# Reordering work in four hand-overs of a two-layer hybrid attention and mixture-of-experts kernel

**Trace summary.** The page is one execution under the profiler, slowest core; times in us unless marked ns, Lnnn a source line. Parts: engine busy times, 40 slices in busy tenths (PEclk is TensorE's granted clock), DMA queues, the critical chain, the costliest instruction groups (busy, mean ns, idle before and its releaser), DMA issues.

```text
span 1250.4 us, 19119 instructions
## 1 busy us (share of the span) xinstructions
PE 1124.9 (90%) x7645; PEld 952.1 (76%) x7645; DVE 684.7 (55%) x1445; ACT 430.6 (34%) x927; POOL 176.0 (14%) x228
## 2 busy tenths in 40 slices
PE   3889999999899899999849999999999989999970
PEld 1667778897787689999737677888999768999960
DVE  1434565545376656666663336655447665666663
ACT  2432345622323423333232233554233342322221
POOL 0011140000020121111031113100002112111103
PEclk9999999999999999999969999999999999999995
DMA  9798882247736459999557899122643644999934
GB/s 318 237 246 220 235 279 69 68 140 258 247 135 235 152 170 344 374 377 371 169 169 208 223 223 275 52 68 73 195 155 104 254 151 166 342 373 376 377 103 169
DMA packets 135178, 272.01 MB, mean 218 GB/s; under 512 B 7152, under 2 KB 89232, under 8 KB 126896
## 3 DMA queue, kind: packets, MB, share of 16 engines
q1 hardware_dynamic: 118992, 219.13, 50.8%
q0 software_dynamic: 15488, 50.01, 14.3%
q10 hardware_dynamic: 608, 1.62, 0.4%
HBM read 248.71 MB, written 22.02 MB: 217 GB/s over the span
## 4 chain that ended last, share of the span: by engine, by line
PE 78%; DVE 8%; DMA 7%; ACT 2%; issue 2%; POOL 2%; SPq 0%; DVEq 0%; ACTq 0%; POOLq 0%
PE ps L1114 18%; PE ps L775 15%; PE ps L904 14%; PE ps L1154 6%; PE ps L1036 5%; PE ps L1051 4%; DMA ring<-in_w_in 4%; PE ps L664 3%; DMA ring<-in_ada_w 2%; PE ps L1106 2%; PE ps L848 2%; PE ps L888 1%; PE ps L870 1%; DMA arena<-scratch_ys,slot_i 1%; PE ps L1161 1%
## 5 line engine op out<-in xcount | busy, mean ns | idle before, releaser
L556 DVE TENSOR_TENSOR w_lo<-ring,w_hi 128x512 fp32r<-128x512 f32 x128 | 87.9, 691 | 154.4 <-ACT w_hi L545 154.4
L545 ACT ACTIVATE w_hi<-ring 128x512 fp32r<-128x512 f32 x128 | 80.4, 631 | 226.5 <-PE ps L775 149.7
L553 DVE TENSOR_TENSOR w_lo<-ring,w_hi 128x512 fp32r<-128x512 f32 x128 | 89.2, 698 | 117.2 <-ACT w_hi L543 117.2
L904 PE MATMUL ps<-h_hi,w_hi 128*128 128x384 f32 x384 | 134.2, 350 | 7.7 <-ACT arena L2118 4.7
L543 ACT ACTIVATE w_hi<-ring 128x512 fp32r<-128x512 f32 x128 | 79.9, 628 | 165.0 <-PE ps L904 100.4
L775 PE MATMUL ps<-w_hi,h_hi 128*128 128x512 f32 x288 | 117.5, 408 | 13.6 <-DVE h_lo L1349 7.6
L904 PE MATMUL ps<-h_hi,w_lo 128*128 128x384 f32 x384 | 128.8, 335 | 0.0
L904 PE MATMUL ps<-h_lo,w_hi 128*128 128x384 f32 x384 | 128.7, 335 | 0.0
L775 PE MATMUL ps<-w_lo,h_hi 128*128 128x512 f32 x288 | 114.4, 397 | 0.0
L775 PE MATMUL ps<-w_hi,h_lo 128*128 128x512 f32 x288 | 113.9, 396 | 0.0
L1114 PEld LDWEIGHTS ps<-arena,ring 128*128 128x128 f32 x960 | 109.7, 192 | 1.6
(11 more groups left out here) (309 smaller groups left out, 2189.3 us busy)
## 6 DMA issues: line engine op xcount, KB each, us to landing
ring<-in_ada_w SPq DMA_DIRECT2D x48, 1024.0 KB, 9.9
ring<-in_w_in SPq DMA_DIRECT2D x48, 1024.0 KB, 5.5
ring<-in_w_down SPq DMA_DIRECT2D x18, 1024.0 KB, 9.1
ring<-in_w_up SPq DMA_DIRECT2D x16, 1024.0 KB, 7.8
ring<-in_w_gate SPq DMA_DIRECT2D x14, 1024.0 KB, 8.3
scratch_ys<-arena POOLq DMA_DIRECT2D x30, 384.0 KB, 6.6
arena<-in_w_gate SPq DMA_DIRECT2D x10, 1024.0 KB, 7.4
ring<-in_w_out SPq DMA_DIRECT2D x8, 1024.0 KB, 4.9
```

The costliest lines, as they stand in the source:

```text
L545: eng.activation(w_hi[:, q % 2], ring[:, slot, 2 * q:2 * q + 2, :], ACT.Copy).then_inc(whi_ready, 1)
L553: eng.tensor_tensor(gate_weights(w_lo, q), ring[:, SLOT[seg, l, c], k0:k0 + 4, j * P:(j + 1) * P], gate_weights(w_hi, q).bitcast(F32), ALU ...
L556: eng.tensor_tensor(w_lo[:, q % 2], ring[:, SLOT[seg, l, c], 2 * q:2 * q + 2, :], w_hi[:, q % 2].bitcast(F32), ALU.subtract).then_inc(wlo_ ...
L904: mm = pe.matmul(ps[:, bank, 0:TOK], gate_weights(wx, q)[:, kk, :], hx[:, k, :], start=(k == 0 and n == 0), stop=(k == KT - 1 and n == 2))
```

**Timings so far.**

| | before |
|---|---|
| time, median of 3 runs (us) | 1250.97 (1250.02 to 1251.53) |
| the profiled execution: time / span (us) | 1252.71 / 1250.4 |
| TensorE busy (us, share) | 1124.9 (90%) |
| VectorE busy (us, share) | 684.7 (55%) |
| ScalarE busy (us, share) | 430.6 (34%) |
| GpSimd busy (us, share) | 176.0 (14%) |
| mean granted TensorE clock | 0.971 |
| share of the chain that ended last: TensorE, VectorE, DMA | 78%, 8%, 7% |

**Reference program.**

```python
def _merge_branches(o_na, o_swa, o_ret, ga, gs, gr, p):
    z = (jax.nn.sigmoid(ga) * (o_na @ p["w_br_na"])
         + jax.nn.sigmoid(gs) * (o_swa @ p["w_br_swa"])
         + jax.nn.sigmoid(gr) * (o_ret @ p["w_br_ret"]))
    return z @ p["w_out"]
...
def _latent_layer(x, mod, p, k_na_c, v_na_c, k_swa_c, v_swa_c, s_ret_c):
    sh1, sc1, g1, sh2, sc2, g2 = mod
    h = _rms(x, p["norm1_g"]) * (1 + sc1) + sh1
    qa, ka, va, qs, ks, vs, qr, kr, vr, gr, ga, gs, gre = _split_in(h @ p["w_in"])
...
    x = x + g1 * _merge_branches(o_na, o_swa, o_ret, ga, gs, gre, p)
    h2 = _rms(x, p["norm2_g"]) * (1 + sc2) + sh2
    return x + g2 * _hier_moe(h2, p)
```

**Patch.** Last two experts: VectorE makes the block gates of experts 14 and 15 ahead of the activation of expert 15, and the first two low parts of expert 15's down weights ahead of the output of expert 14; ScalarE makes the first two high parts earlier to suit. Gate to branch projections: the transposes of the last two attention blocks come after the last gate product, ahead of the last modulation chunk, into other banks; the first two high and low parts of the branch weights come ahead of the split of the attention output, the last gate after half of that split, and VectorE's copy of the modulation rows after it. Turn of the layers: the first two high and low parts of the next layer's input weights are made before the gathered rows are added. Router: the tiles are transposed in the order 1, 2, 0, the four gate broadcasts come ahead of the rank products, and five clock-keeping products follow in place of three.

```diff
@@ -54,6 +54,8 @@
 ADA_AFTER = ((0, 0, 0, 0, 0, 2, 2, 2, 2, 2, 1, 1), (0, 0, 0, 0, 0, 1, 1, 1, 1, 0, 0, 0))
 
 IN_ATTENTION = 21
+
+OT_BANK = {6: 5, 7: 7}
 
 
 def chunk_order():
@@ -995,6 +997,14 @@
                             mod_sums(l + 1, 0)
                         if c == 10 and l + 1 < DEPTH:
                             mod_columns(l + 1, 0)
+                        if c == G_CHUNKS - 1:
+                            pe.wait_ge(mod_ready, MODS.index((l + 1, 0) if l + 1 < DEPTH else (l, 4)) + 1)
+                            pe.wait_ge(ro_ready, l * 1 + 1)
+                            for j in (6, 7):
+                                c0 = QR + (j - 6) * P
+                                for t in range(TILES):
+                                    mm = pe.transpose(ps[:, OT_BANK[j], t * P:(t + 1) * P], zt[:, t, c0:c0 + P], ident)
+                                mm.then_inc(ot_psum, 1)
                         for n in range(taken, taken + ADA_AFTER[l][c]):
                             if n < 4:
                                 ada_chunk(l, 5, n)
@@ -1003,14 +1013,7 @@
                         taken += ADA_AFTER[l][c]
 
 
-                pe.wait_ge(gate_ready, l * GT + GT)
-                pe.wait_ge(ada_row, ADA_ROW[(l + 1, 1) if l + 1 < DEPTH else (l, 5)] + 1)
-                pe.wait_ge(ro_ready, l * 1 + 1)
-                for j in (6, 7):
-                    c0 = QR + (j - 6) * P
-                    for t in range(TILES):
-                        mm = pe.transpose(ps[:, j, t * P:(t + 1) * P], zt[:, t, c0:c0 + P], ident)
-                    mm.then_inc(ot_psum, 1)
+                pe.wait_ge(gate_ready, l * GT + GT - 1)
 
 
                 for j in range(KT):
@@ -1026,6 +1029,8 @@
                     for h in range(2):
                         if j == 0:
                             pe.wait_ge(o_lo, l * KT + 4 * h + 4)
+                            if h == 1:
+                                pe.wait_ge(gate_ready, l * GT + GT)
                         q = 2 * (j % 2) + h
                         pe.wait_ge(wlo_ready, l * QUARTERS + 4 * (SPLIT["br"] + j // 2) + q + 1)
                         for kk in range(4):
@@ -1069,17 +1074,19 @@
                     mm = pe.matmul(ps[g:g + 32, 6, 0:TOK], rw[:, k, :], hT[:, k, :], start=(k < 4), stop=(k >= 4), tile_position=(0, g))
                 mm.then_inc(loT_psum, 1)
 
-                for t in range(TILES):
+                for t in (1, 2, 0):
                     for k in range(KT):
                         mm = pe.transpose(ps[:, 2 * t + k // 4, (k % 4) * P:(k % 4 + 1) * P], hT[:, k, t * P:(t + 1) * P], ident)
                     mm.then_inc(h2_psum, 1)
-                    if t == 0:
+                    if t == 1:
                         pe.wait_ge(loT_ready, l + 1)
                         for tt in range(TILES):
                             mm = pe.matmul(ps[:, 7, tt * 20:(tt + 1) * 20], loT[:, tt * P:(tt + 1) * P], cst[:, C_SUM:C_SUM + 20],
                                            start=True, stop=True)
                         mm.then_inc(lo_psum, 1)
 
+                pe.wait_ge(h2_ready, l * TILES + 2)
+                broadcast_moe_gate(l)
                 ones = cst[:, C_ONE:C_ONE + 1].to_broadcast([P, P])
                 pe.wait_ge(hot_ready, l * 2 + 1)
                 pe.matmul(ps[:, 6, 64:128], cst[:, C_BEFORE:C_BEFORE + P], hotsum[:, 0:4, :].rearrange("p t e -> p (t e)"),
@@ -1089,8 +1096,7 @@
 
 
                 pe.wait_ge(h2_ready, l * TILES + TILES)
-                broadcast_moe_gate(l)
-                keep_clock(7, 3)
+                keep_clock(7, 5)
                 pe.wait_ge(places_ready, l * 2 + 2)
                 for k in range(2):
                     for t in range(TILES):
@@ -1253,6 +1259,11 @@
                     dve.wait_ge(init_dve, 13)
                     dve.tensor_tensor(decv, decv, back, ALU.add).then_inc(init_dve, 1)
 
+            def first_low_quarters(ll):
+
+                for q in range(2):
+                    lo_quarter(dve, ll, "z", 0, q)
+
             for l in range(DEPTH):
                 def done(item):
 
@@ -1313,8 +1324,7 @@
                         mod_row_copy(0, 1)
                         modulation(0, 1)
                     if which == 0 and l == 0:
-                        for q in range(2):
-                            lo_quarter(dve, l, "z", 0, q)
+                        first_low_quarters(0)
                     dve.wait_ge(mod_ready, MODS.index((l, 3 * which + 1)) + 1)
                     def piece(k, c):
 
@@ -1326,9 +1336,6 @@
                     if l or which:
                         for k in range(4):
                             piece(k, 0)
-                        if which == 0:
-                            for q in range(2):
-                                lo_quarter(dve, l, "z", 0, q)
                         for k in (0, 1, 4, 5):
                             piece(k, 1)
                         if which == 0:
@@ -1612,16 +1619,14 @@
                             modulation(l + 1, 0)
                     elif q == 1 and c in (7, 9):
                         ada_rows(l, 5, c // 9)
+                lo_quarter(dve, l, "br", 0, 0)
+                lo_quarter(dve, l, "br", 0, 1)
+                for j in range(KT):
+                    dve.wait_ge(o_hi, l * KT + j + 1)
+                    o = qkT[:, j if j < 4 else j + 4, :] if j < 6 else ps[:, OT_BANK[j], 0:TOK]
+                    dve.tensor_tensor(h_lo[:, j, :], o, h_hi[:, j, :].bitcast(F32), ALU.subtract).then_inc(o_lo, 1)
                 if l + 1 < DEPTH:
                     ada_rows(l + 1, 1, 1)
-
-
-                for j in range(KT):
-                    dve.wait_ge(o_hi, l * KT + j + 1)
-                    o = qkT[:, j if j < 4 else j + 4, :] if j < 6 else ps[:, j, 0:TOK]
-                    dve.tensor_tensor(h_lo[:, j, :], o, h_hi[:, j, :].bitcast(F32), ALU.subtract).then_inc(o_lo, 1)
-                    if j % 4 == 3:
-                        lo_quarter(dve, l, "br", 0, j // 4)
 
 
                 dve.wait_ge(gate_ready, l * GT + GT)
@@ -1885,8 +1890,8 @@
                         done(("down", l, e - 2))
                     dve.tensor_tensor(aT[:, par], act_t[:, par], ps[:, 2 + par, 2 * CAP:4 * CAP], ALU.mult).then_inc(a_made, 1)
 
-                def down_low(e):
-                    for q in range(4):
+                def down_low(e, pieces=range(4)):
+                    for q in pieces:
                         i = 4 * blocks(l, e) + q
                         dve.wait_ge(down_hi, i + 1)
                         dve.tensor_tensor(down_piece(h_lo, i), down_source(l, e, q), down_piece(h_hi, i).bitcast(F32),
@@ -1897,8 +1902,9 @@
                     dve.tensor_tensor(a_piece(w_lo, e % 2), aT[:, e % 2], a_piece(w_hi, e % 2).bitcast(F32),
                                       ALU.subtract).then_inc(a_lo_ready, 1)
 
-                def output_copied(e):
-                    link(block_gate(e))
+                def output_copied(e, gate_made=False):
+                    if not gate_made:
+                        link(block_gate(e))
                     dve.wait_ge(y_psum, blocks(l, e) + 1)
                     if e >= 4:
                         dve.wait_ge(y_stored[e % 4], l * Y_STORES[e % 4] + 16 * (e // 4))
@@ -1913,13 +1919,19 @@
                 activation_low(0)
                 for e in range(1, N_EXP):
                     down_low(e - 1)
+                    if e == N_EXP - 1:
+                        dve.wait_ge(y_second, l * N_EXP + e)
+                        link(block_gate(e - 1))
+                        link(block_gate(e))
                     activated(e)
                     if e + 1 < N_EXP:
                         inputs_copied(e + 1)
                     activation_low(e)
-                    output_copied(e - 1)
-                down_low(N_EXP - 1)
-                output_copied(N_EXP - 1)
+                    if e == N_EXP - 1:
+                        down_low(e, (0, 1))
+                    output_copied(e - 1, e == N_EXP - 1)
+                down_low(N_EXP - 1, (2, 3))
+                output_copied(N_EXP - 1, True)
 
 
                 dve.wait_ge(routed, l + 1)
@@ -1947,6 +1959,8 @@
                     dve.sem_inc(ov_b, 2 * EXTRA)
 
 
+                if l + 1 < DEPTH:
+                    first_low_quarters(l + 1)
                 for t in range(TILES):
                     dve.wait_ge(yg_loaded[2 * t], l * 16 + 16)
                     link(dve.tensor_tensor(x[:, t, :], x[:, t, :], yg[:, 0, t], ALU.add))
@@ -2017,6 +2031,10 @@
                 def done(item):
                     act.wait_ge(chunk_done, SEQ[item] + 1)
 
+                if l:
+                    done(("down", l - 1, N_EXP - 1))
+                    for q in range(2):
+                        hi_quarter(act, l, "z", 0, q)
                 squares(l * XR + 1, l > 0)
 
 
@@ -2053,8 +2071,9 @@
                             piece(k, 1)
                             high_part(k // 2)
 
-                for q in range(2):
```

(25 more changed lines are left out.)

**After the run.** About level: a run takes 0.43% less time than it did.

The changed kernel took 1247.67 us (median of 22 runs, 1241.96 to 1254.12), the kernel before 1252.62 us beside it (22 runs, 1249.56 to 1260.02). The ratio is 0.9957, with a 95% interval of 0.9943 to 0.9971: 5.4 us faster (0.0043 x 1252.62; the medians are 4.95 us apart), where 8.5 us were forecast. The forecast time of 1242.5 us and its range (up to 1246) were missed; the direction was right. The time was missed by 5.2 us: 3.5 us of that is the gain (8.5 against 4.95), and 1.65 us is the base, since the forecast was counted from 1250.97 us, the median of three runs, and the kernel before took 1252.62 us beside the changed one.

A forecast was written before the change was run, and what follows sets the result against it. TensorE, busy 90% of the span, was taken to bound the kernel, its idle time mostly in hand-overs. Gains of 5.0 + 1.3 + 1.4 + 0.8 = 8.5 us gave 1242.5 us, range 1238.5 to 1246.

The forecast's parts named there:

- The forecast of 2.5 us a layer: Last experts: gates made during the activation wait and half the low parts ahead of outputs end the last product 2.5 us earlier.
- The turn of the layers: Between the layers: two low parts (1.28 us) move into the wait for the gathers, winning 1.3 us once.
- The branches: First branch product, waiting 1.67 us: moving a low part and a row copy gives 1.0 us in layer 0, 0.4 in layer 1.
- The router: Four broadcasts (5.33 us) move into TensorE's wait ahead of the ranks; VectorE's chain sets the end, 0.4 us per layer, 0.8 total.
- The strongest way to a slower kernel: Lower-clock broadcasts delay ranks about 3 us per layer and last outputs meet a store under way: 1254 us; slower 0.03.
- the rival: Router part is worth its forecast or nothing, the missing gain lying in the other three parts; no chance given.

**Why the prediction was right in direction and wrong in size.**

**The measured gain and its main cause.** The kernel became 5.4 us faster, and most of that comes from the last expert of each layer: with that part alone the kernel before took 0.9958 of its time, a gain of 5.3 us (interval 2.5 to 8.0). TensorE had stood still for 2.7 us before the last down products, because VectorE made a block gate and two outputs ahead of the low parts (the rest of each weight behind its rounded copy) that those products need. With the gates made earlier and the low parts in two pairs the last down product ends 6.8 us after the hidden products in place of 9.5 (mean of four layers with the old order: 9.73, 8.47, 9.91, 9.85). Of the 2.7 us about 0.2 us is given back between the last product and the first tile gathered (12.62 us on average in two traces with the old order, 12.83 in six with the new). The forecast of 2.5 us a layer, 5.0 us in all, came out, but partly by luck. It counted VectorE work moved out of the way, 1.27 us for a gate and 1.24 us for two low parts. The order alone won less: in the one layer where the clock stayed full after the old wait the last product ended after 8.47 us, so 1.7 us is won there, and a wait of 0.82 us is left between the pairs. In the other three layers with the old order the low clock fell on the down products behind the wait (0.76 on average from 616 to 623 us in layer 0 of the kernel before) and cost 1.3 to 1.4 us more; in the twelve layers traced with the new order it did not. The forecast had left out both the wait that stays and the clock, and they nearly cancel.

**The turn of the layers: right.** The step said that two low parts, 1.28 us together, could move into the wait for the gathers, for 1.3 us. From the first gathered tile to the first product of layer 1 it was 15.49 us before and 14.23 us after, 1.26 us less.

**The branches: right.** The step gave 1.0 and 0.4 us. From the last gate product to the first branch product it was 4.38 and 3.68 us before, 3.36 us in both layers after: 1.02 and 0.32 us.

**The router: the step that failed.** The step said that four broadcasts of the gate move into TensorE's wait ahead of the products that rank the tokens, that VectorE's chain then sets the end, and that 0.4 us is won in each layer, 0.8 us in all. It held for the order of the work: where the clock stayed full, the stretch from the first router product to the first expert product took 24.3 us in place of 24.7 to 24.8. But it took the clock of the later products for granted. Before, TensorE waited 3.08 us ahead of the rank products, and the low clock after that wait fell on the broadcasts (5.05 to 6.54 us in place of 3.70). Most of that cost nothing, as VectorE's chain was still at work: five of six such stretches took 24.7 to 24.8 us, one 26.2. The change fills that wait and leaves 1.75 us of idle time later, after five clock-keeping products (products whose result is thrown away, there to keep TensorE busy); in five of six layers the low clock then fell on the 48 products that choose the first expert's rows, and all that follows waits for them. They took 7.2 to 8.5 us in place of 5.6. Over six layers with the broadcasts moved and five clock-keeping products (25.95, 27.23, 27.25, 24.34, 25.98, 27.22) the stretch averages 26.3 us, over six with the old order (24.84, 24.70, 26.19, 24.83, 24.83, 24.77) 25.0 us: a loss of 1.3 us a layer, 2.6 us in all, in place of a gain of 0.8.

That the gap is the cause was shown by filling it: with seven clock-keeping products and nothing else changed, the 48 products took 5.6 us in all four traced layers and the stretch 24.3 to 24.4 us. Measured side by side, the kernel with seven ran in 0.9906 [0.9879, 0.9933] of the time before and the one with five in 0.9961 [0.9940, 0.9982]. Another measurement of the kernel with seven gave 0.9941 [0.9918, 0.9964], which by itself does not part the two, so the size of the gain in time is less sure than the cause of the slow products. The Trainium skill says in "TensorE: Matmul & The Clock Gate", Part 1, under "What's actually happening", that "the default state is throttled, and activity releases the throttle"; the trace agrees, with the clock at 0.62 on average over the 3.6 us in which the slow products begin and 0.92 over the next 4.5 us of work.

**The sum.** With the terms as measured in the traces (last experts, turn, branches, router) it is 5.0 + 1.3 + 1.3 - 2.6 = 5.0 us, and the runs gave 5.4 (3.6 to 7.1), where 8.5 were forecast: 3.4 of the 3.5 us between 8.5 and 5.0 are the router's. The forecast time had a second fault, of 1.65 us: it was counted from 1250.97 us, and the kernel before took 1252.62 us beside the changed one. Counted from there, 8.5 us would have been 1244.1 us. The strongest way to a slower kernel, as the forecast put it, had the clock in it, but on the broadcasts: these ran at the full clock, 3.70 us in place of 5.33. Its other half, that the earlier outputs meet a store still under way, can be no more here than the 0.2 us given back above. The danger was in the idle time that the broadcasts left behind.

**What stays open.** That the router part by itself costs time is told by the traces, not by the clock on the wall: the kernel with that part put back took 0.9944 [0.9921, 0.9967], and with that part alone 1.0006 [0.9983, 1.0029], neither of which can be told from the rival, that this part is worth its 0.8 us or nothing. It also stays open why the same gap left the clock full in one layer of six.

**What to carry to other kernels.**

Before work is moved out of a place where TensorE waits, look at what runs after each idle stretch in the old and the new order: an idle stretch costs its length, and then often the low clock on products soon after it, so it should stand ahead of work that nobody waits for. Where a wait ahead of critical products can't be removed, fill it up to its end with products that are thrown away; here 1.75 us of idle time cost up to 2.9 us behind it, and with two more such products a layer the stretch lost none of that. And judge a change of a few microseconds by its own stretch in several traces: one pair of spans mixes it with low clocks elsewhere.

**What the runs showed of the hardware.**

- An idle 1.75 us, with 12 small products and a short second wait (0.17 to 0.35 us) behind it, was followed by the low clock in five of six layers, and with the 1.75 us filled in none of four. The same gap did not always bring it: in one execution, with the router part alone changed, the 48 products took 8.53 us in layer 0 and 5.60 us in layer 1. The Trainium skill's page "TensorE: Matmul & The Clock Gate", Part 1, under "What's actually happening", calls the number of slow products at a kernel's start run-variable for one and the same kernel. Here the difference is between two layers of one execution, while two executions of the changed kernel gave the same 7.23 and 8.51 us.
- Longer waits: after the 3.08 us ahead of the rank products the low clock came in all six layers traced with the old order, after the 2.7 us ahead of the last down products in three of four.
- The fall comes late: in layer 0 of the changed kernel the token products right after the gap still ran at the full clock (1.00 from 437.80 to 439.40), and the slow ones were those behind them.
- The spread from run to run goes with the granted clock: among the 22 runs of the changed kernel the span was 1239.9 us at a mean clock of 0.976 and 1252.0 us at 0.966.
